# Differential-attention scores on the two row halves of the array, and the memory projections and the cross query with their side work spread anew over ACT and DVE

**Trace summary.** How to read it: one execution, slowest core, us unless ns; L and a number is a source line. 1 busy time by engine, 2 the same in 40 slices (tenths; PEclk the granted TensorE clock), 3 DMA queues, 4 the chain that set the end, 5 groups by cost and what they waited for, 6 DMA issues and landing times.

```text
span 2719.3 us, 48175 instructions
## 1 busy us (share of the span) xinstructions
PE 2588.2 (95%) x19513; PEld 2462.7 (91%) x19513; DVE 1233.6 (45%) x2123; ACT 927.9 (34%) x1680; POOL 64.1 (2%) x199
## 2 busy tenths in 40 slices
PE   6999999999998899999999999999999988999998
PEld 6999998996697799999989999989867977999998
DVE  4444325445746554442264442253456656444323
ACT  3222223225643532222242222232356435322221
POOL 1000000001100000000000000000110000000000
PEclk9999999999998999999999999999999889999999
DMA  6223322332023023333223333233311311223321
GB/s 182 85 85 91 92 86 94 115 109 63 30 84 106 24 70 89 89 91 94 71 71 88 90 88 96 80 95 118 114 38 49 106 55 47 78 85 87 97 86 65
DMA packets 383971, 229.80 MB, mean 85 GB/s; under 512 B 6636, under 2 KB 371198, under 8 KB 383840
## 3 DMA queue, kind: packets, MB, share of 16 engines
q1 hardware_dynamic: 378272, 206.59, 25.8%
q0 software_dynamic: 4368, 16.92, 1.8%
q10 hardware_dynamic: 1200, 4.46, 0.4%
HBM read 214.39 MB, written 18.79 MB: 86 GB/s over the span
## 4 chain that ended last, share of the span: by engine, by line
PE 88%; DVE 6%; ACT 3%; DMA 1%; issue 1%; SPq 0%; DVEq 0%; ACTq 0%
PE psum L632 72%; PE psum L607 4%; PE psum L868 4%; PE psum L688 3%; PE psum L887 2%; DVE w_lo L1371 2%; PE psum L889 1%; ACT w_hi L1055 1%; DVE x L1409 1%; PE psum L881 1%; DVE u_lo L1366 1%; PE psum L647 1%; DMA w_raw<-in_w_ffn_gu 0%; DVE y_mix L1406 0%; DVE y_ffn L1406 0%
## 5 line engine op out<-in xcount | busy, mean ns | idle before, releaser
L632 PE MATMUL psum<-u_hi,w_hi 128*128 128x272 f32 x3840 | 816.9, 292 | 27.4 <-DVE w_lo L1371 14.9
L632 PE MATMUL psum<-u_hi,w_lo 128*128 128x272 f32 x3840 | 809.3, 290 | 0.0
L632 PE MATMUL psum<-u_lo,w_hi 128*128 128x272 f32 x3840 | 807.5, 289 | 0.0
L1055 ACT ACTIVATE w_hi<-w_raw 128x1024 fp32r<-128x1024 f32 (+1 forms) x336 | 376.6, 1121 | 1140.0 <-PE psum L632 1061.4
L632 PEld LDWEIGHTS psum<-u_hi,w_hi 128*128 128x128 f32 x3840 | 611.5, 190 | 32.7 <-DVE w_lo L1371 18.0
L632 PEld LDWEIGHTS psum<-u_lo,w_hi 128*128 128x128 f32 x3840 | 612.5, 190 | 0.0
L632 PEld LDWEIGHTS psum<-u_hi,w_lo 128*128 128x128 f32 x3840 | 609.1, 190 | 0.0
L1371 DVE TENSOR_TENSOR w_lo<-w_raw,w_hi 128x1024 fp32r<-128x1024 f32 (+1 forms) x336 | 436.7, 1300 | 352.4 <-ACT w_hi L1055 351.5
L632 PE MATMUL psum<-h_hi,w_hi 128*128 128x272 f32 x1408 | 307.8, 290 | 0.4
L632 PE MATMUL psum<-h_lo,w_hi 128*128 128x272 f32 x1408 | 305.1, 288 | 0.0
L632 PE MATMUL psum<-h_hi,w_lo 128*128 128x272 f32 x1408 | 305.1, 288 | 0.0
(11 more groups left out here) (223 smaller groups left out, 2397.3 us busy)
## 6 DMA issues: line engine op xcount, KB each, us to landing
w_raw<-in_w_ffn_gu SPq DMA_DIRECT2D x176, 512.0 KB, 3.8
w_raw<-in_w_ffn_dn SPq DMA_DIRECT2D x64, 704.0 KB, 4.7
w_raw<-in_w_in SPq DMA_DIRECT2D x48, 512.0 KB, 3.8
w_raw<-in_w_out SPq DMA_DIRECT2D x16, 512.0 KB, 4.1
w_raw<-in_w_ckv SPq DMA_DIRECT2D x16, 512.0 KB, 4.1
bias_tab_dram<-bias_rev_dram POOLq DMA_DIRECT2D x1, 5120.0 KB, 21.6
table<-bias_tab_dram SPq DMA_DIRECT2D x16, 320.0 KB, 3.0
out<-k_nat POOLq DMA_DIRECT2D x4, 1024.0 KB, 5.1
```

Source lines behind the costliest of these rows:

```text
L632: pe_last[0] = pe.matmul(psum[:, bank + part, 0:c1 - c0], w, xx[:, c0:c1], start=s0, stop=s1)
L1055: return act.activation(out, src, ACT.Copy, scale=scale)
```

**Old kernel.**

| what | value |
|---|---|
| time, median of 3 runs | 2715.04 us (2713.97 to 2716.89) |
| the profiled execution: its own time, its span | 2721.04 us, 2719.3 us |
| mean granted TensorE clock | 0.976 of full speed |
| busy in the span | PE 2588.2 us (95%), DVE 1233.6 (45%), ACT 927.9 (34%), POOL 64.1 (2%) |
| the chain that ended last, by engine | PE 88%, DVE 6%, ACT 3%, DMA 1% |
| weights' cuts: ACT w_hi x336, DVE w_lo x336 | 1121 and 1300 ns each |

**Reference program.**

```python
# group B: 4 heads, two softmax maps of depth 64 each, values of depth 128
s = jnp.einsum('bqhid,bkhid->bihqk', qblk, k).astype(jnp.float32) * DHB ** -0.5
s = s - slopes[:, None, None] * dist
s = jnp.where(visible, s, NEG_INF)
p = jax.nn.softmax(s, axis=-1)
a = p[:, 0] - lam * p[:, 1]
return jnp.einsum('bhqk,bkhe->bqhe', a.astype(v.dtype), v)
...
# memory keys and values: 256 tokens, 1024 -> 2 x 512
mk, mv = jnp.split(rmsnorm(mem, g) @ w_ckv, 2, axis=-1)
...
x = x + rmsnorm(mix, g[3])
qc = (rmsnorm(x, g[4]) @ w_cq[l]).reshape(B, T, HC, DHC)
oc = cross_attend(qc, mem_k, mem_v).reshape(B, T, HC * DHC) @ w_co[l]
```

**Patch.** The scores of the two maps of a head in group B no longer go through q_pad. Map 0 takes rows 0 to 63 of qk and of the keys, map 1 rows 64 to 127. POOL's padding serves group A alone. In the memory stage ACT now also takes the copies of the turned keys and values (kv_nat) and makes x's high parts and squares two tiles behind the weights' cuts; DVE cuts the low weights behind the update of x, and makes x's low parts after the last update in place of after each half. The four cross queries go to four pairs of banks (0, 4, 2, 6), the norm's spread moves into the third tile, the first two tiles no longer wait for kv_nat, cross-attention starts at the third kept query, and the two cuts of the cross output's first weights move into the steps of cross-attention, with a table warm-up of ACT ahead of it.

```diff
 def schedule():
 
     n = {"slot": 0, "use": 0, "score": 0, "unit": 0, "biased": 0, "expd": 0, "turned": 0, "split": 0,
-         "cache": 0, "combined": 0}
+         "cache": 0, "combined": 0, "padded": 0}
     uses_all = []
     in_bank = [None] * BANKS
     padded = ([], [])
...
                         s["biased"] = n["biased"]
                         n["biased"] += 1
 
-                        side = u["h"] % 2 if u["kind"] == "A" else m
+                    if u["kind"] == "A":
+                        side = u["h"] % 2
                         s["pad"] = (side, len(padded[side]) % 2)
                         s["pad_free"] = padded[side][-2] if len(padded[side]) >= 2 else None
                         padded[side].append(s["use_no"])
+                        s["padded"] = n["padded"]
+                        n["padded"] += 1
                     u["scores"].append(s)
                     uses.append(s)
                 if u["kind"] == "B":
...
     def in_bank(g, m):
         return 6 if (g, m) == (0, 2) else 2 * (m % 2)
 
-    CQ_BANK = (0, 2, 4, 2)
+    CQ_BANK = (0, 4, 2, 6)
     OUT_BANK = (4, 6, 0, 2, 0, 2, 0, 2)
 
     def probs_at(it):
...
         def pad_query(l, it):
             u, (side, place_) = it["of"], it["pad"]
             part = slice(64 * side, 64 * side + 64)
-            tile = u["h"] // 2 if u["kind"] == "A" else 8 + u["h"]
+            tile = u["h"] // 2
             rows = rows_of(u["i"])
             if it["pad_free"] is not None:
                 pool.wait_ge(slot_ready, l * TOTAL["use"] + it["pad_free"] + 1)
...
             pe.wait_ge(x_inverse, q + 1)
             spread(inv_x, 3 * half, bank).then_inc(x_spread, 1)
 
-        def first_chunks(pair, q, norm_late=None, spread_late=None):
+        def first_chunks(pair, q, norm_late=None, spread_late=None, second=2):
 
             def sweep(slot, bank, half, weight, part, first=False, last=False):
                 for k in range(KD):
...
             pe.wait_ge(w_lo_ready, 2 * pair + 1)
             sweep(0, 0, 0, w_lo, 0)
             pe.wait_ge(w_hi_ready, 2 * pair + 2)
-            sweep(1, 2, 0, w_hi, 0, first=True)
+            sweep(1, second, 0, w_hi, 0, first=True)
             if spread_late:
                 spread_late()
             pe.wait_ge(w_lo_ready, 2 * pair + 2)
-            sweep(1, 2, 0, w_lo, 0)
+            sweep(1, second, 0, w_lo, 0)
             sweep(0, 0, 0, w_hi, 1, last=True)
-            sweep(1, 2, 0, w_hi, 1, last=True)
+            sweep(1, second, 0, w_hi, 1, last=True)
 
             sweep(0, 0, 1, w_hi, 0, first=True)
             sweep(0, 0, 1, w_lo, 0)
-            sweep(1, 2, 1, w_hi, 0, first=True)
+            sweep(1, second, 1, w_hi, 0, first=True)
             sweep(0, 0, 1, w_hi, 1, last=True).then_inc(chunk_done, 1)
-            sweep(1, 2, 1, w_lo, 0)
-            sweep(1, 2, 1, w_hi, 1, last=True).then_inc(chunk_done, 1)
+            sweep(1, second, 1, w_lo, 0)
+            sweep(1, second, 1, w_hi, 1, last=True).then_inc(chunk_done, 1)
 
         def u_in(k):
             return u_hi[:, k, :], u_lo[:, k, :]
...
                     if u["unit"] >= 2:
                         pe.wait_ge(o_kept, l * TOTAL["unit"] + u["unit"] - 1)
                     n = keys_of(u)
+                    if u["kind"] == "C" and (u["h"], u["i"]) == (0, ORDER[0]):
+                        pe.wait_ge(qc_ready, l * 4 + 4)
                     if u["i"] == NT:
                         if u["kind"] == "C":
                             pe.wait_ge(cmv_loaded, l * 16 + 16)
...
             h, i = u["h"], u["i"]
             rows, frames = rows_of(i), slice(i * 128, i * 128 + rows_of(i))
             if u["kind"] == "C":
+                pe.wait_ge(qc_ready, l * 4 + h + 1)
                 if i == NT:
                     pe.wait_ge(cache_kept, l * TOTAL["cache"] + TOTAL["cache"])
                 keys = (mk_t if i < NT else cmk_t)[:, h, :]
                 return pe.matmul(bank_ap(bank, rows, NMEM), qc[:, h, frames], keys, start=True, stop=True)
             tile, base, cached = (h // 2, 0, 4) if u["kind"] == "A" else (h, 8, 8)
-            pe.wait_ge(q_padded, l * TOTAL["biased"] + it["biased"] + 1)
-            q = q_pad[:, it["pad"][0], it["pad"][1], 0:rows]
-            k = qk[:, base + 4 + tile, :]
+            if u["kind"] == "A":
+                pe.wait_ge(q_padded, l * TOTAL["padded"] + it["padded"] + 1)
+                part = slice(0, 128)
+                q = q_pad[:, it["pad"][0], it["pad"][1], 0:rows]
+            else:
+                part = slice(64 * it["map"], 64 * it["map"] + 64)
+                q = qk[part, base + tile, frames]
+            k = qk[part, base + 4 + tile, :]
             if i < NT:
                 return pe.matmul(bank_ap(bank, rows, keys_of(u)), q, k[:, 0:keys_of(u)], start=True, stop=True)
             pe.wait_ge(cache_kept, l * TOTAL["cache"] + cached)
-            pe.matmul(bank_ap(bank, rows, PAST), q, (kc_t if u["kind"] == "A" else kcb_t)[:, tile, :], start=True, stop=True)
+            pe.matmul(bank_ap(bank, rows, PAST), q, (kc_t if u["kind"] == "A" else kcb_t)[part, tile, :], start=True, stop=True)
             return pe.matmul(bank_ap(bank, rows, SAMPLE, PAST), q, k[:, SEQ:T], start=True, stop=True)
 
 
...
 
 
             q = 4 * l + 2
-            pe.wait_ge(kv_nat, l * 8 + 8)
-            first_chunks(base + AT_CQ, q)
+            first_chunks(base + AT_CQ, q, second=CQ_BANK[1])
             norm_x(q, 6)
-            for m in range(2, 4):
-                if m == 3:
+
+            def spreads(k):
+                if k == 3:
                     spread_x(q, 0, 6)
                     spread_x(q, 1, 7)
-                    pe.wait_ge(qc_ready, l * 4 + 2)
-                chunk(base + AT_CQ + 1, m % 2, CQ_BANK[m], u_in, range(KD), True, True).then_inc(chunk_done, 1)
-            pe.wait_ge(qc_ready, l * 4 + 4)
+            for m in range(2, 4):
+                if m == 2:
+                    pe.wait_ge(kv_nat, l * 8 + 8)
+                else:
+                    pe.wait_ge(r_pre_kept, 2 * q + 2)
+                chunk(base + AT_CQ + 1, m % 2, CQ_BANK[m], u_in, range(KD), True, True,
+                      spreads if m == 2 else None).then_inc(chunk_done, 1)
+            pe.wait_ge(qc_ready, l * 4 + 3)
             attention(l, CROSS)
 
 
...
                 keep_late()
                 root_of_y(l, st, 1)
 
-        def attention(l, steps):
-            for step in steps:
+        def attention(l, steps, between=()):
+            for t, step in enumerate(steps):
+                if t in between:
+                    between[t]()
                 for u in step["turn"]:
                     ub, rows, n = u["unit"] % 2, rows_of(u["i"]), keys_of(u)
                     act.wait_ge(turned, l * TOTAL["unit"] + u["unit"] + 1)
...
                 cut_hi(base + AT_OUT + m // 2 + 1, m % 2)
             root_of_y(l, 1, 0)
             root_of_y(l, 1, 1)
-            for m in range(KD):
-                half, p = divmod(m, 4)
-                cut_hi(base + AT_CKV + m // 2 + 1, m % 2)
-                high(q + 1, half, 2 * p, 4)
-                high(q + 1, half, 2 * p + 1, 4)
-                square_x(q + 1, half, p)
+            def keep_memory(t):
+
+                act.wait_ge(kv_turned, l * 8 + t + 1)
+                dst = (mk_nat if t < 4 else mv_nat)[:, :, (t % 4) * 128:(t % 4 + 1) * 128]
+                copy(dst, psum[:, 2 + t % 2, 0:NMEM].rearrange("p (i n) -> p i n", i=2)).then_inc(kv_nat, 1)
+            for m in range(KD + 2):
+                if m < KD:
+                    cut_hi(base + AT_CKV + m // 2 + 1, m % 2)
+                if 1 <= m <= KD:
+                    keep_memory(m - 1)
+                if m >= 2:
+                    half, p = divmod(m - 2, 4)
+                    high(q + 1, half, 2 * p, 4)
+                    high(q + 1, half, 2 * p + 1, 4)
+                    square_x(q + 1, half, p)
 
 
             q = 4 * l + 2
...
             root_of_x(q, 6)
             keep_r(q, 0, 6)
             keep_r(q, 1, 7)
-            cut_hi(base + AT_CQ + 2, 0)
-            cut_hi(base + AT_CQ + 2, 1)
-            attention(l, CROSS)
+            warm(ACT.Exp)
+            attention(l, CROSS, {6: lambda: cut_hi(base + AT_CQ + 2, 0), 9: lambda: cut_hi(base + AT_CQ + 2, 1)})
             warm(ACT.Sqrt)
             crossed = base + AT_CO
 
...
             if more:
                 late_sums(q + 1, after)
 
-        def attention(l, steps):
+        def attention(l, steps, between=()):
             for t, step in enumerate(steps):
+                if t in between:
+                    between[t]()
                 for it in step["uses"]:
                     if it["use"] == "score":
                         bias(l, it)
...
                     for i in range(2):
                         dve.tensor_scalar(mem[:, i, :], mem[:, i, :], meminv[:, i:i + 1], None, ALU.mult).then_inc(mem_normed, 1)
 
-            def memory_tile(m):
+            def memory_copy(m):
 
```

(30 more changed lines are left out.)

**Forecast.** PE was taken to bound the kernel, except in the memory stage, where DVE does. Scores 4, memory stage 8.5 and cross query 4.5 sum to 17 us a layer, 34 in two: 2681 us, range 2669 to 2697.

**Effect.** Faster: a run takes 1.3% less time than it did.

The changed kernel takes 2678.57 us (median of 4 runs, 2676.47 to 2680.91) against 2715.28 us (2713.97 to 2716.89), a ratio of 0.9867 with a 95% interval of 0.9853 to 0.9881: 36.7 us or 1.3% faster. The profiled execution took 2678.19 us, its span is 2676.4 us. The profiled execution of the kernel before, with 2721.04 us, lay 5.8 us above its median, so the two profiles differ by more (42.9 us) than the medians do.

A forecast was written before the change was run, and what follows sets the result against it.

The forecast's parts named there:

- DVE binds the memory stage, and relieving it gives 8.5 us a layer: Memory stage: DVE busy 27.2 of 29.0 us; up to 9.7 us of PE waits, 8.5 counted as gained.
- the stretch that the forecast counted: Memory stage from 811.2 to 845.2 us in the kernel before, 34.1 us, of which PE's work was put at 24.4.
- four pairs of banks and moved cuts give 4.5 us net in the query: Cross query, 35.1 us: 5 to 6 us of waits for kept queries and two cuts mostly go, 4.5 net.
- The forecast cost of the moved cuts: Cross-attention: the two cuts moved into it cost perhaps 1 us there, already taken off the query's 4.5 net.
- nothing is counted for the clock: A busier PE might keep a clock above the memory stage's 0.84; this was left out of the sum.
- one pass in four of the scores runs together, 4 us a layer: Group B scores: map 0's second pass overlaps map 1's first, 4.7 us a layer, counted as 4 with DVE near its limit.

The follow-up runs named there:

- the first four experiments: Kernel before with new scores alone (2712.95 us) or memory division alone (2696.16); changed kernel with scores back on q_pad (2686.80) or low parts after each half (2678.93).
- the last two: Kernel before with only the query's banks, waits and moved cuts, 2692.27 us; changed kernel with copies of turned keys and values back on DVE, 2677.48 us.

**Why the prediction came out near the time, and which of its steps did not hold.**

**The main cause.** PE no longer stands between the memory tiles and cross-attention. In the kernel before, its first query product waited 4.7 us for the last copy of turned values, which DVE did only after eight low parts of x (3.29 us); the fourth query tile waited 1.9 us for its bank; and cross-attention waited 3.1 us for two cuts (1.07 and 1.23 us) and the last kept query. With nothing but those waits taken away, by other banks, a later wait, the norm's spread within the third tile and later cuts, and with DVE's work in the memory stage left as it was, the kernel took 2692.3 us against 2716.0: 23.7 us, where the whole change brings 36.7. The new division of the memory stage's work alone (copies on ACT, low parts of x at the end) took it to 2696.2 us, 20.0 us. Both together, without the new scores, gave 29.3 us and not 43.7, since they cure partly the same stretch: memory stage and query of layer 0 took 76.0 us before, 66.9 with the division alone, 58.4 with the waits alone and 57.5 with both and the scores. So in that stretch the new division adds about 1 us once the waits are gone. By whole times it adds 5.5 us in two layers (2692.3 to 2686.8), but the runs of the kernel with both spread over 12.6 us, which leaves open how much of that is real.

**Forecast: DVE binds the memory stage, and relieving it gives 8.5 us a layer.** The size came near: from the second part of the first memory tile to the first query product, the stretch that the forecast counted, 34.0 us became 24.2 us. The cause held only in part. Busy for 27.2 of 29.0 us, DVE looked like the limit; yet with the eight copies put back on DVE the kernel took 2677.5 us, and with the low parts put back after each half 2678.9, both the changed kernel's 2678.6. A memory tile took PE 3.07 us from start to start in the kernel before, while no low parts were in the way, and takes 3.07 to 3.39 us in the changed one. What cost time was the order in DVE's queue, that is what stood ahead of the one instruction that PE waited for: with the low parts put back, PE waits once for 3.0 us for low weights behind them. The low parts are a plain trade: put back, they lengthen the memory stage by 3.7 us and shorten the query by 3.5.

**Forecast: four pairs of banks and moved cuts give 4.5 us net in the query.** The query gave 5.6 (35.1 to 29.5 us) in the changed kernel, and 9.1 (26.0 us) with the waits alone, because there no low parts are left for its beginning. The forecast took its products as 14.2 us and twice 7 or less, though the fourth tile's took 7.8, partly because the clock was at 0.51 over its first 3.4 us. The forecast cost of the moved cuts, 1 us in cross-attention, may well have come: the stage went from 36.1 to 35.5 us, but its busy time fell from 31.8 to 30.4 us as the clock rose from 0.96 to 1.00, and PE's idle time in it rose from 4.3 to 5.1 us.

**Forecast: nothing is counted for the clock.** That was the mis-sized term, and it is the hardest to size. Of the 18.5 us saved in memory stage and query of a layer, 11.1 are PE's idle time, which the forecast put at 13; 7.4 are the same products done in less busy time, at a granted clock of 1.00 in place of 0.80 and 0.89. But 3.1 of the 7.4 lie at the head of the memory stage, ahead of every wait that the change removes: 6.9 us at a clock of 0.55 before, 3.8 us at 1.00 after, behind the same wait of 1.3 us. The kernel before with the new scores alone has the same memory stage, with a clock of 1.00 at its head, and took 39.1 and 37.6 us for it in its two layers, where the kernel before took 40.9 and 40.8. The changed kernel without the new scores took 31.3 us for it in one layer, at 0.89, and 27.8 in the other, at 1.00. So these 3.1 us belong to the profiled executions and are not shown to be the change's. The other 4.3 us go with the waits: the 96 products of the first query tiles took 14.19 us before and 11.96 once nothing held PE up ahead of them. They are a balance, since the changed kernel's query has 28.6 us of busy time where 26.0 are enough at the same clock of 1.00 when the low parts come earlier. By the Trainium skill, "TensorE: Matmul & The Clock Gate", Part 1, the clock has two levels and is set by how busy PE has been; the trace agrees in part. The clock was at 0.50 or 0.51 after the waits of 1.9 and 3.1 us and around the one of 4.7 us, and stayed at 1.00 after the changed kernel's longest wait in these stages, 1.4 us, but the low clock at the head of the stage came or stayed away behind the same wait. How much of a gap costs how much clock is not shown here.

**Forecast: one pass in four of the scores runs together, 4 us a layer.** Too little on PE and too much in the time. Two maps over 512 keys went from 1.88 to 1.13 us in four passes: in the trace two passes start at 714.87 us and the other two at 715.41, so they run two by two. By the Trainium skill, "TensorE: Matmul & The Clock Gate", Part 3, products on distinct row groups run at the same time; the trace agrees, with the two starts of a pair within 0.01 us. But a head went only from 12.0 to 11.4 us: most of what PE saves there turns into waits for DVE. Over the group PE is busy for 5.3 us less and idle for 3.4 us more; its waits for DVE's combination of the two maps are six, 4.0 us in all, against two and 2.2 us before. Group B shortened by 2 us a layer (59.2 to 57.3 us), and by less in layer 1 (59.3 to 58.5), where the clock was lower. With the scores alone changed the kernel took 2712.95 us against 2716.12, a ratio whose interval (0.9969 to 1.0002) holds 1. On top of the other parts they were worth 8.2 us by medians (2686.8 to 2678.6), but the first of these kernels spread over 12.6 us, so that their share is between about 3 and 8 us.

So 17 us a layer were forecast, from 4 for the scores, 8.5 for the memory stage and 4.5 for the query, and 18.4 came. On the forecast's own stretches layer 0 shows 1.9, 9.8 and 5.6, with 0.6 more in cross-attention: 17.9. That the sum came so near is partly luck: the clock, counted as nothing, is 4.3 us of it, while the idle time that went was 2 us less than forecast and the scores brought half of theirs.

**What to carry to other kernels.**

When an engine is busy for 90% of a stage, look at what the other engine waits for by name before work is taken off it: here PE waited 4.7 us for one copy of 0.34 us that stood behind eight unrelated instructions, more than the eight copies took together, and a later wait cured it without moving any work between engines. Parts of a change that are good alone may cure the same stretch, so run each alone and both together before their gains are added. A stage that follows such waits at a granted clock under 1.00 can give back more than the waits when they go: count its busy time at full clock as well, and look at other kernels that share a stage before a gain in clock there is put down to the change.

**What the runs showed of the hardware that was not expected.**

- Two fp32 products on different row halves run together, both passes of each: 1.13 us for four passes over 512 columns against 1.88 on full rows. The gain is less than half of the time, as the starts of one pair of passes and the next lie 0.53 us apart and those of two passes on full rows 0.43.
- The same stretch of the same kernel can get a low clock in one layer and not in the other, behind the same wait of 1.3 us: the changed kernel without the new scores took 31.3 us for the memory stage at a granted clock of 0.89 and 27.8 us at 1.00.
- The start of the second FFN, which no kernel here touched, took 44.7 us at a granted clock of 0.96 and 49.3 us at 0.83 in the two layers of one execution, with DVE's and ACT's work the same. Differences of under 5 us a layer between two profiles can be this alone.
- The kernel before varied by 14 us (2708.69 to 2722.84, 13 runs) in the comparisons of the first four experiments, by 8 us in those of the last two and by 3 us in those of the change.
